# Reciprocal square roots of a decoder trunk's norms by ln and exp on ScalarE, and one subtraction of a layernorm on GpSimd

### What is the reference?

```python
def rmsnorm(x, g):
    xf = xf * lax.rsqrt(jnp.mean(xf * xf, axis=-1, keepdims=True) + EPS)
    return (xf * g).astype(x.dtype)

def layernorm(x, g, b):
    mu = jnp.mean(xf, axis=-1, keepdims=True)
    xc = xf - mu
    var = jnp.mean(xc * xc, axis=-1, keepdims=True)
    return xc * lax.rsqrt(var + EPS) * g + b

def conv_module(h, ...):
    a = h @ w_pw1 + b_pw1
    z = a[..., :D_MODEL] * jax.nn.sigmoid(a[..., D_MODEL:])
    y = depthwise_conv_31(z) + b_dw
    y = jax.nn.silu(layernorm(y, ln_g, ln_b))
    return y @ w_pw2 + b_pw2, ...

def swiglu(h, w_gate, w_up, w_down):
    return (jax.nn.silu(h @ w_gate) * (h @ w_up)) @ w_down

# per layer: x = x + g1 * mixer(modulate(rmsnorm(x))); x = x + g2 * swiglu(modulate(rmsnorm(x)))
```

### What does the change do?

Every `1/sqrt` but the one of the gMLP's prompt rows (which is computed on VectorE without either function) becomes `exp(-0.5 * ln(scale * v + EPS))`: two activations on ScalarE in place of one activation and a VectorE reciprocal. The convolution's layernorm keeps its result in PSUM bank 7, so that bank stays reserved until the half is scaled. Its mean subtraction goes to GpSimd, into the queue that also issues the weight DMAs, one chunk ahead of the VectorE multiplication; the Silu follows one chunk later than before.

```diff
@@ rms_stats, norm_mod_gen, norm_task, final_task, last_down, sample_gen, ffn_sample_norm, ln_stats: all alike
-        act(RSTD, PS[:, b, :], AF.Sqrt, [B_PS[b]], [B_RSTD], bias=EPS, scale=1.0 / D)
-        recip(RSTD, RSTD, [B_RSTD], [B_RSTD])
+        act(RSTD, PS[:, b, :], AF.Ln, [B_PS[b]], [B_RSTD], bias=EPS, scale=1.0 / D)
+        act(RSTD, RSTD, AF.Exp, [B_RSTD], [B_RSTD], scale=-0.5)
@@ ln_gen
-            PS_RES.clear()
+            PS_RES.discard(6)
             tt(RS, MEAN, MEAN, ALU.mult, [B_MEAN], [B_RS])
             tt(MSQ, MSQ, RS, ALU.subtract, [B_MSQ, B_RS], [B_MSQ])
-            act(RS, MSQ, AF.Sqrt, [B_MSQ], [B_RS], bias=EPS, scale=1.0)
-            recip(RS, RS, [B_RS], [B_RS])
+            RP, B_RP = PS[:, 7, 0:256], B_PS[7]
+            act(MSQ, MSQ, AF.Ln, [B_MSQ], [B_MSQ], bias=EPS, scale=1.0)
+            act(RP, MSQ, AF.Exp, [B_MSQ], [B_RP], scale=-0.5)
...
+            def psub(o, m, r, w):
+                S.comp('pool', lambda g_, o=o, m=m: g_.tensor_tensor(out=o, in0=o, in1=m, op=ALU.subtract), r, w)
+
+            def scale(c):
+                Yv = X[:, c, h * 1024:(h + 1) * 1024].rearrange("p (b s) -> p b s", b=4)
+                bx = [ta.xb[c], tb.xb[c]]
+                tt(Yv, Yv, RP.unsqueeze(1).broadcast_to([128, 4, 256]), ALU.mult, bx + [B_RP], bx)
...
             for c in range(KC):
                 Yv = X[:, c, h * 1024:(h + 1) * 1024].rearrange("p (b s) -> p b s", b=4)
                 bx = [ta.xb[c], tb.xb[c]]
-                tt(Yv, Yv, MEAN.unsqueeze(1).broadcast_to([128, 4, 256]), ALU.subtract, bx + [B_MEAN], bx)
-                tt(Yv, Yv, RS.unsqueeze(1).broadcast_to([128, 4, 256]), ALU.mult, bx + [B_RS], bx)
+                psub(Yv, MEAN.unsqueeze(1).broadcast_to([128, 4, 256]), bx + [B_MEAN], bx)
                 if c > 0:
-                    silu(c - 1)
+                    scale(c - 1)
+                if c > 1:
+                    silu(c - 2)
                 yield
+            scale(KC - 1)
+            if h == 1:
+                PS_RES.clear()
+            silu(KC - 2)
             silu(KC - 1)
             yield
```

More of the change, by code:

```diff
@@ L93, in __init__ @@
         self.stream = {e: [] for e in self.ENG}
-        self.cnt = {'pe': 0, 'act': 0, 'dve': 0}
+        self.cnt = {'pe': 0, 'act': 0, 'dve': 0, 'pool': 0}
         self.waited = {e: {} for e in self.ENG}
@@ L566, in rms_stats @@
         mm_group(PS[:, b, 0:N], [(ONESB[:, :], SQ[:, c, 0:N]) for c in range(KC)], [B_SQ, B_ID], [B_PS[b]])
-        act(RSTD[:, 0:N], PS[:, b, 0:N], AF.Sqrt, [B_PS[b]], [B_RSTD], bias=EPS, scale=1.0 / D)
-        recip(RSTD[:, 0:N], RSTD[:, 0:N], [B_RSTD], [B_RSTD])
+        act(RSTD[:, 0:N], PS[:, b, 0:N], AF.Ln, [B_PS[b]], [B_RSTD], bias=EPS, scale=1.0 / D)
+        act(RSTD[:, 0:N], RSTD[:, 0:N], AF.Exp, [B_RSTD], [B_RSTD], scale=-0.5)
     def norm_mod(T, l, which, SQ, B_SQ, RSTD, B_RSTD, TMPF, B_TMPF, Hc, B_H, TMPF2=None, B_TMPF2=None):
@@ L633, in ln_stats @@
         stt(MSQ[:, 0:N], PS[:, b2, 0:N], 1.0 / dim, MSQ[:, 0:N], ALU.mult, ALU.subtract, [B_PS[b2], B_MSQ], [B_MSQ])
-        act(RS[:, 0:N], MSQ[:, 0:N], AF.Sqrt, [B_MSQ], [B_RS], bias=EPS, scale=1.0)
-        recip(RS[:, 0:N], RS[:, 0:N], [B_RS], [B_RS])
+        act(RS[:, 0:N], MSQ[:, 0:N], AF.Ln, [B_MSQ], [B_RS], bias=EPS, scale=1.0)
+        act(RS[:, 0:N], RS[:, 0:N], AF.Exp, [B_RS], [B_RS], scale=-0.5)
     class Tasks:
@@ L794, in stats @@
                      [B_PS[b]])
-            act(RSTD[:, h, :], PS[:, b, 0:W], AF.Sqrt, [B_PS[b]], [B_RS[h]], bias=EPS, scale=1.0 / D)
-            recip(RSTD[:, h, :], RSTD[:, h, :], [B_RS[h]], [B_RS[h]])
+            act(RSTD[:, h, :], PS[:, b, 0:W], AF.Ln, [B_PS[b]], [B_RS[h]], bias=EPS, scale=1.0 / D)
+            act(RSTD[:, h, :], RSTD[:, h, :], AF.Exp, [B_RS[h]], [B_RS[h]], scale=-0.5)
         def out(h):
@@ L1111, in sample_gen @@
             mm_group(PS[:, b, 0:N], [(ONESB[:, :], HBS[:, c, :]) for c in range(KC)], [B_HBS, B_ID], [B_PS[b]])
-            act(RSs, PS[:, b, 0:N], AF.Sqrt, [B_PS[b]], [B_ST2], bias=EPS, scale=1.0 / D)
-            recip(RSs, RSs, [B_ST2], [B_ST2])
+            act(RSs, PS[:, b, 0:N], AF.Ln, [B_PS[b]], [B_ST2], bias=EPS, scale=1.0 / D)
+            act(RSs, RSs, AF.Exp, [B_ST2], [B_ST2], scale=-0.5)
             tt(T33, samp.x3, RSs.unsqueeze(1).broadcast_to([128, KC, N]), ALU.mult, [samp.xb, B_ST2], [B_SA])
@@ L1277, in ffn_sample_norm @@
             mm_group(PS[:, b, 0:NS], [(ONESB[:, :], HFS[:, c, :]) for c in range(KC)], [B_HFS, B_ID], [B_PS[b]])
-            act(RSs, PS[:, b, 0:NS], AF.Sqrt, [B_PS[b]], [B_ST2], bias=EPS, scale=1.0 / D)
-            recip(RSs, RSs, [B_ST2], [B_ST2])
+            act(RSs, PS[:, b, 0:NS], AF.Ln, [B_PS[b]], [B_ST2], bias=EPS, scale=1.0 / D)
+            act(RSs, RSs, AF.Exp, [B_ST2], [B_ST2], scale=-0.5)
             tt(T3S, samp.x3, RSs.unsqueeze(1).broadcast_to([128, KC, NS]), ALU.mult, [samp.xb, B_ST2], [B_T3S])
```

### What does the profiler show before the change?

One profiled execution on the slowest core, in us unless ns is written; L12 is line 12 of the kernel. 1 busy time (PEld: TensorE's weight loads), 2 busy tenths in 40 slices (PEclk: granted clock), 3 DMA queues, 4 the chain that ended last, 5 costly groups with the idle time before them and its releaser, 6 DMA issues.

```text
span 1927.7 us, 27873 instructions; the slowest of 8 cores (1911.9 to 1927.7 us)
## 1 busy us (share of the span) xinstructions
PE 1682.2 (87%) x10184; PEld 815.9 (42%) x10184; DVE 985.1 (51%) x1615; ACT 589.7 (31%) x834; POOL 61.9 (3%) x117
## 2 busy tenths in 40 slices
PE   1677989857999999997988898988779999999986
PEld 0244545323444444443444444433334444444443
DVE  2365684754544355335655565655544344354457
ACT  2345565635311110124242323434441111111133
POOL 1000000000000000000000000000000000000000
PEclk7799989878999999999989999998989999999998
DMA  9962488063133045140536642544230301340013
GB/s 176 238 143 54 87 192 190 22 193 67 28 56 67 12 66 88 22 66 1 108 73 127 155 110 88 127 99 151 91 58 1 66 15 20 53 73 7 1 56 121
DMA packets 41898, 162.39 MB, mean 84 GB/s; under 512 B 3328, under 2 KB 15360, under 8 KB 27778
## 3 DMA queue, kind: packets, MB, share of 16 engines
q0 software_dynamic: 17568, 112.87, 30.6%
q1 hardware_dynamic: 24196, 47.73, 7.7%
HBM read 214.07 MB, written 27.72 MB: 125 GB/s over the span
## 4 chain that ended last, share of the span: by engine, by line
PE 67%; DVE 11%; ACT 8%; DMA 8%; issue 6%; DVEq 0%; ACTq 0%; SPq 0%; POOL 0%; POOLq 0%
PE PS L444 62%; PE PS L453 4%; ACT L465 1%; ACT HF L465 1%; DVE ST L1427 1%; DVE X L481 1%; DMA Wada<-w_ada 1%; DMA Wpw<-w_pw 1%; DVE gTM L481 1%; DMA scr_z<-ZT 1%; DVE gRS L487 1%; DMA Wgo<-scr_wo 1%; ACT HB L465 1%; DVE fRS L487 1%; DVE ST L481 1%
## 5 line engine op out<-in xcount | busy, mean ns | idle before, releaser
L444 PE MATMUL PS<-HF,Wg 128*128 128x512 bf16 x1408 | 340.2, 385 | 32.7 <-ACT HF L465 31.9
L444 PE MATMUL PS<-HF,Wu 128*128 128x512 bf16 x1408 | 335.1, 381 | 0.0
L444 PE MATMUL PS<-HID,Wd 128*128 128x512 bf16 (+1 forms) x1440 | 319.9, 380 | 15.8 <-DVE HID L469 14.4
L469 DVE TENSOR_TENSOR HID<-SGT,PS 128x512 bf16<-128x512 f32 x176 | 120.6, 686 | 408.0 <-PE PS L444 375.9
L465 ACT ACTIVATE SGT<-PS 128x512 f32<-128x512 f32 x176 | 104.7, 596 | 693.2 <-PE PS L444 633.3
L481 DVE SCALAR_TENSOR_TENSOR X<-PS,MOD,X 128x512 f32<-128x512 f32 (+1 forms) x392 | 262.7, 733 | 104.0 <-PE PS L444 104.0
L444 PEld LDWEIGHTS PS<-HF,Wg 128*128 128x128 bf16 x1408 | 138.2, 99 | 200.9 <-issue 41.9
L444 PEld LDWEIGHTS PS<-HID,Wd 128*128 128x128 bf16 x1440 | 141.0, 99 | 183.6 <-issue 28.1
L444 PEld LDWEIGHTS PS<-HF,Wu 128*128 128x128 bf16 x1408 | 138.4, 98 | 169.5 <-issue 6.2
L444 PE MATMUL PS<-HB,Wpw 128*128 128x512 bf16 x512 | 119.5, 393 | 25.8 <-DMA Wpw<-w_pw 11.4
L444 PE MATMUL PS<-Wv,H 128*128 128x512 bf16 x512 | 121.9, 381 | 18.1 <-DVE MOD L469 13.3
(11 more groups left out here) (182 smaller groups left out, 1442.2 us busy)
## 6 DMA issues: line engine op xcount, KB each, us to landing
Wada<-w_ada POOLq DMA_DIRECT2D x24, 1024.0 KB, 10.5
Wgu<-scr_wu POOLq DMA_DIRECT2D x12, 1024.0 KB, 6.1
Wgo<-scr_wo POOLq DMA_DIRECT2D x12, 1024.0 KB, 6.4
Wg<-w_gate POOLq DMA_DIRECT2D x10, 1024.0 KB, 9.9
Wu<-w_up POOLq DMA_DIRECT2D x10, 1024.0 KB, 15.1
Wd<-w_down POOLq DMA_DIRECT2D x10, 1024.0 KB, 13.8
X<-xp SPq DMA_DIRECT2D x8, 1024.0 KB, 15.4
Wpw<-w_pw POOLq DMA_DIRECT2D x6, 1024.0 KB, 17.8
```

The lines of the kernel that those rows point to most:

```text
L444: ins = pe.matmul(out, lhsT=l, rhs=r, start=(first and i == 0), stop=(last and i == n - 1))
L469: return S.comp('dve', lambda v, o=out, a=in0, b=in1, op=op: v.tensor_tensor(out=o, in0=a, in1=b, op=op), reads, writes)
```

### How fast was the old version?

| | before |
|---|---|
| time, median of 3 runs | 1929.14 us (1924.55 to 1929.53) |
| profiled execution, its own time | 1929.21 us |
| span of the profiled core | 1927.7 us (cores 1911.9 to 1927.7) |
| TensorE busy (PE) | 1682.2 us, 87% |
| VectorE busy (DVE) | 985.1 us, 51% |
| ScalarE busy (ACT) | 589.7 us, 31%, of it 52 table loads, 66.7 us |
| GpSimd busy (POOL) | 61.9 us, 3% |

### What was expected?

TensorE was taken to bound the kernel, standing still behind serial norm pieces. Norms 15 us plus layernorm 2 us made 17 us, weighed down to 14 us for possible table loads: 1915 us, between 1903 and 1928.

### Did it help?

New time over old: 0.9826, so faster.

| | before | after |
|---|---|---|
| time, median | 1926.94 us (1924.55 to 1929.53) | 1895.25 us (1892.63 to 1897.32, and one of 1978.26) |
| ratio of the times | | 0.9826 (95% interval 0.9802 to 0.9850) |
| profiled execution, its own time | 1929.21 us | 1897.32 us |
| VectorE busy | 985.1 us | 911.7 us |
| ScalarE busy, table loads in it | 589.7 us, 52 | 604.2 us, 52 |

By the ratio the change saves 1.7%, some 33 us. In some executions part of the cores runs for a while at a granted clock of 0.81, and so takes longer: the ratios leave out the slowest of these (here the one of 1978.26 us), and the tables of stages leave out the cores concerned.

The account below looks back on a forecast made before the run.

Parts of the forecast that it names:

- A norm ends 2.75 us earlier: Norms whose reciprocal the next step waits for: a 0.60 us activation replaces the 3.35 us reciprocal, ending them 2.75 us earlier.
- Nine such norms are on the chain, 25 us, and elsewhere a matmul or a DMA ends next, so 60% of it, 15 us: Reciprocals gRS and fRS on the chain of waits: nine norms at 2.75 us, 25 us, counted at 60%: 15 us.
- The discount: Norms on the chain: only 60% of 25 us counted, because elsewhere matmul work or a DMA ends next.
- The tables: All norms: if ln and exp each want their own table, nine loads of 1.28 us take 12 us off the sum.
- the strongest way that the prediction named for a loss: Some twenty norms: one more table load each, 26 us of ScalarE, about 1931 us; slower by over 0.3%: 0.09.
- The layernorm's part gives 2 us: Convolution's layernorm: eight subtractions of 1.22 us leave VectorE per half; 2 us gained in half 1, 0 in half 0.
- GpSimd's subtraction may take twice VectorE's time unnoticed: Layernorm: a chunk lasts about 3.5 us beside matmuls, so GpSimd's subtraction can take more than twice VectorE's time unnoticed.
- the forecast 2 us: Layernorm, half 1: TensorE stands 20.6 us until HF is ready; with ScalarE nearly full, only 2 us gained.
- half 0, which the prediction held to be fixed by DMA round trips: Layernorm, half 0: its end is a series of DMA round trips up to BBC, which stays: 0 us gained.
- a hedge of 3 us for the tables: Sum of 17 us if ln and exp share a table, 12 us less if not; weighed between, at 14 us.

### Why the direction was right and the size wrong

**The main cause.** The kernel became faster (1895.25 us against 1926.94 us, ratio 0.9826 with an interval of 0.9802 to 0.9850) because the reciprocal left the serial chain of each norm. A 512-wide reciprocal held VectorE for 3.35 us; the exp that replaces it takes 0.63 us on ScalarE, directly behind the ln. Until the first scaled chunk is there, ScalarE's queue stands, and with it the activations behind that empty TensorE's PSUM banks. In the gMLP's last product this wait fell from 4.47 to 0.96 us. The gain is waiting alone: in the mean of the cores TensorE's matmuls took 1675.6 us before and 1675.8 us after, and TensorE stood still for 245.5 us before and 210.4 us after.

Four of its waits behind norms (for `HID`, the hidden product of both FFNs, and at the gMLP's end for `HF`, a norm's result, and `Uf`, an activation) came to 32.4 us before and 16.4 us after. With 16 reciprocals put back on VectorE where nothing waits for their result, they are still 16.4 us; with the waiting time put back on ScalarE by four copies of the result in each of 16 norms, and VectorE left free, they are 30.8 us. So these 16 of the 35 us come from the norms' shorter chain and not from a freer VectorE. Another 4.8 us come from VectorE's queue: in the convolution a reciprocal stood there behind an instruction of 4.14 us, and TensorE's wait for `SG`, the gate of the convolution's input, fell from 8.7 to 3.9 us; with the copies on ScalarE it is 4.1 us.

The totals say less. With the copies the ratio to before was 1.0010 (0.9966 to 1.0054): the whole gain was gone, but the copies also kept ScalarE from other work. With the reciprocals put back it was 0.9946 (0.9904 to 0.9988), so that about a third of the gain was left; the four cores with a comparable clock kept 21 of 35 us, and those reciprocals also stood ahead of needed work. How the rest of the gain divides between chain and queue stays open.

**"A norm ends 2.75 us earlier": right.** From a norm's table load to the next load, five norms in FFN 0, the gMLP and FFN 1 became shorter by 2.5 to 2.8 us each in the mean of the cores (from 7.09 to 4.30 us in FFN 1).

**"Nine such norms are on the chain, 25 us, and elsewhere a matmul or a DMA ends next, so 60% of it, 15 us": this term failed, and it is most of the miss.** The count was right: the chain of the kernel before runs through nine whole reciprocals of the two names. With the layernorm's subtraction left on VectorE and all else changed, the kernel took 1890.81 us, a ratio of 0.9784 (0.9742 to 0.9825), and the mean span of the cores fell by 41.3 us: 11.4 us in the convolution, 6.8 us around the two norms at the end of FFN 0, 14.6 us in the gMLP, 4.6 us in the last FFN and 3.9 us in the final norm of the last tile. Two things were wrong. The discount had no row behind it: at the end of FFN 0 and of FFN 1 the chain named two reciprocals each, 5.5 us by the prediction's price, and there TensorE's waits for `HID` fell by 4.6 and 5.3 us, 84% and 96% of it instead of 60%. And counting only the reciprocals that the chain names left out those that it passes by: in the convolution it named two of the eight full reciprocals whole and part of a third, and the wait for `SG` that fell by 4.8 us stood behind one that it didn't name. There the products of the convolution stand in one queue with the reciprocals. Of the 13.5 us that the 16 reciprocals put back cost, 6.6 us came there.

**The tables: the fear was unfounded.** The prediction put the sum between "ln and exp share a table" and "one load more per norm". The kernel has 52 loads before and 52 after, and the exp follows the ln without one. The Trainium skill says so in "ScalarE: Activation LUTs", section "Table sets: the hidden batching unit": ln then exp needs one load, because one set has both; the trace agrees. The same fear was the strongest way that the prediction named for a loss, 1931 us; it didn't occur.

**"The layernorm's part gives 2 us; GpSimd's subtraction may take twice VectorE's time unnoticed": no gain, and probably a small loss.** It took 2.39 us in the mean against 1.22 us, about what was allowed for, but it wasn't unnoticed. With the subtraction back on VectorE the ratio was 0.9784 instead of 0.9826 (the intervals overlap a little), and the mean span of the cores over four executions some 2.7 us shorter; the layernorm's part alone was no gain (ratio 1.0024, 0.9993 to 1.0054). In half 1 the forecast 2 us came: TensorE's wait for `HF` fell from 20.6 to 18.8 us in the mean of the cores, and is 21.1 us with the subtraction on VectorE. The failed step is that GpSimd was priced by its own duration. Beside it a scaling on VectorE that takes 0.43 us took 6.50 us, and TensorE stood 4.93 us behind it. The wait it caused came to 5.7 us in the mean of the cores, and to nothing without the subtraction on GpSimd. It lengthened half 0, which the prediction held to be fixed by DMA round trips: the product behind it started 3.3 us later.

**The sum.** 1915 us, 14 us less than the time of before that the prediction had, was forecast from a discounted 15 us for the norms, 2 us for the layernorm and a hedge of 3 us for the tables. Without the discount and the hedge, and with nothing for the layernorm, the nine norms alone would have given about 25 us. The rest of the measured 33 us is what the chain didn't name: the 4.8 us of `SG` are shown, the remainder isn't told apart.

### What carries over to other kernels?

A serial step in a background task cost nearly its full time here where its consumer sat at the head of an in-order queue that also frees PSUM banks: look for "idle before" on the engine that empties the banks, not for the busy share of the engine that does the step. Don't discount the steps that the chain of waits already names, and ask what stands in the same queue behind those it doesn't name. Before work goes to GpSimd, list what VectorE runs beside it: operations with all inputs in SBUF may stand until GpSimd is done, whereas those with an input in PSUM went on.

### What was not expected of the hardware?

VectorE and GpSimd blocked each other by kind of operand. The multiplication of X by a result in PSUM took 1.21 us beside GpSimd (at 251.51 us in the timeline of the changed kernel above), as without it. A product and a difference of two SBUF operands each waited for the subtraction in progress; timeline of the changed kernel, half 1:

```profile
361.81 18.94 POOL L1044 TENSOR_TENSOR X<-X,MEAN 128x1024 f32<-128x1024 f32 x8 [53.62 <-DVE MEAN L481]
362.10 0.42 DVE L481 SCALAR_TENSOR_TENSOR MSQ<-PS,MSQ 128x256 f32<-128x256 f32 x1
362.44 1.99 DVE L469 TENSOR_TENSOR RS<-MEAN 128x256 f32<-128x256 f32 x1
...
364.54 2.38 DVE L469 TENSOR_TENSOR MSQ<-MSQ,RS 128x256 f32<-128x256 f32 x1
```

The last two take 0.41 and 0.43 us in the kernel before. `TENSOR_SCALAR` on SBUF was worse: it did not get its turn between two subtractions but ended behind the last of the row: 3.77 us with a row of two, 6.50 us with a row of four in which it started during the second.

The Trainium skill has the mechanism in "SBUF — State Buffer", section "Who interferes with whom": an exclusive pair of ports shared by the two engines, which VectorE wants for two SBUF inputs or for the fast modes of `tensor_scalar`. The trace agrees with it on what is blocked and what is not. That section lets the second to issue wait until the first finishes, which the 2.0 and 2.4 us bear out; the 6.50 us are longer than any one GpSimd instruction here (at most 2.53 us), and there the measurement decides.
